# First modulation tiles by one-column fp32 matmuls on TensorE in an eight-core macaron block

## The chip, the cores and the metric

One Trainium2 chip, eight cores, one program on each. Core c computes the 128 output tokens that start at 128·c, and needs the 512 tokens before them as well, so each core works on T = 640 tokens. The metric is the device time in microseconds of the slowest core. Nothing is exchanged between the cores.

## The reference, cut to what matters

```
mod = silu(c) @ w_ada + b_ada                 # 9 * 1024 columns: shift, scale, gate of three sub-layers
h = rms_norm(x, g) * (1 + scale0) + shift0
x = x + 0.5 * (1 + gate0) * swiglu(h, w_ffn1_in, w_ffn1_out)
h = rms_norm(x, g) * (1 + scale1) + shift1
x = x + (1 + gate1) * hybrid_mixer(h, ...)     # attention over 9 chunks of 64, short convolution
h = rms_norm(x, g) * (1 + scale2) + shift2
x = x + 0.5 * (1 + gate2) * swiglu(h, w_ffn2_in, w_ffn2_out)
x = rms_norm(x, g_final)
```

The case is about the first line for the shift and scale of the first sub-layer, and about the h that they make.

## The kernel before, in words

x is held transposed, with the model's 1024 channels as eight rows k of 128 partitions by 640 tokens. Every large product is made of three fp32r matmuls: an operand is split into a high part, which ScalarE makes by a cast, and a low part, the difference, which VectorE or GpSimd makes (`product`, L1458 to L1464, gives high·high, high·low and low·high). So each weight block passes ScalarE (`split_hi`, L651) and VectorE (`split_lo`, L961; L537 on GpSimd for the blocks in `POOL_LOW`, L118) before TensorE can use it, and each row of h does too.

The program is written by hand, a list for each engine with semaphores between them. SyncE issues the loads in order (L484 to L510): x by rows, small, the row of c spread over 128 partitions, then modulation tiles (`load_ada`, 512 KB each, six slots) mixed with weight chunks (`load_chunk`). A modulation tile holds for 128 output columns the 1024 numbers of w_ada. `ADA` (L144) sets the order: scale and shift of row 0, then of row 4, of row 1 and so on (`K_ORDER`), 16 tiles in all for the first sub-layer.

The first stage is this. ScalarE squares the eight rows of x (L665), VectorE adds them (L1020), TensorE sums over partitions by one-column matmuls (L1527), VectorE makes the variance, GpSimd the power -0.5 (L518), and TensorE spreads it over the partitions (L1477, the pair `pair[3]`). The even tiles (scale) are multiplied with silu(c) and summed by one VectorE instruction (`ada_sum`, L973); of the odd ones (shift) VectorE takes the first, and for the seven others GpSimd multiplies (`shift_product`, L550) and ScalarE sums (`shift_total`, L702 and L704). For a row VectorE then makes x · scale · rstd (`first_scaled`, L1037), ScalarE adds the shift in place (L681) and casts the high half in two parts (L684), and VectorE subtracts for the low half (`first_low`, L1044).

TensorE follows with `first_units` (L1533): a unit (i, j) is the contribution of row number i, in that order of rows, to output block j, six matmuls of 128x320. Four units of a row fill the four PSUM pairs, which hold gate and up of the first two hidden tiles, G = 0 and 1. The order is (0,0) (0,1) (1,0) (1,1) (0,2) (0,3) (1,2) (1,3), then rows 2 to 7 with j = 0 to 3.

GpSimd also makes half of the window sums of h (L566) as soon as rows are there; they are used in the units from G = 4 on, and VectorE makes the other half inside G = 1 (L1156). After the first stage TensorE takes G = 2 and 3 (96 matmuls each), then the down product of that part. ScalarE's list there is silu of G = 0, four splits, the cast of hidden tile 0 (L785, it waits for four window sums by GpSimd, since the hidden tiles lie where h was), silu of G = 1, four splits, hidden tile 1 (which waits for all eight) and so on.

## Time and profile before

| what | us |
|---|---|
| median of 2 runs | 774.5 (773.5 to 775.5) |
| the profiled execution | 773.17 |
| its span on the slowest core, 3 | 771.3 |
| spans of the other cores | 759.2 to 764.9 |
| TensorE busy | 690.5 (90%) |
| VectorE busy | 593.1 (77%) |
| ScalarE busy | 337.3 (44%) |
| GpSimd busy | 289.0 (37%) |

The profile is of core 3. The 1.9 us between the span and the execution's own time lie around the first and the last instruction. A busy TensorE is not a TensorE at its peak: its clock has two levels, and the same matmul takes about twice as long from start to start at the lower one. The stage that the change touches is the first tenth of the span, and the shares of the whole span say nothing of it.

### The profile page before, as it was taken

What the parts mean: (1) busy time and instruction counts of PE and PEld (TensorE: products, weight loads), DVE (VectorE), ACT (ScalarE), POOL (GpSimd) and SP (SyncE); (2) the same over time, 40 slices, a digit from 0 to 9 for tenths busy, and PEclk for the clock granted to TensorE, in tenths of its full rate; (3) what the DMA queues carried; (4) which work ended last, traced back from release to release, by engine and by line L of the source; (5) the groups of instructions that cost most, each with busy time, mean ns of one, the idle gap of its engine ahead of it and who ended that gap; (6) DMA issues with size and microseconds to landing.
All of it is one profiled execution on the core that took longest, in us unless ns stands there. A gap on an engine that the chain in (4) does not pass through costs nothing.

```text
span 771.3 us, 10672 instructions; the slowest of 8 cores (759.2 to 771.3 us)
## 1 busy us (share of the span) xinstructions
PE 690.5 (90%) x4059; PEld 636.3 (82%) x4059; DVE 593.1 (77%) x779; ACT 337.3 (44%) x541; POOL 289.0 (37%) x174
## 2 busy tenths in 40 slices
PE   1467989898999899998899999999999999799994
PEld 1367989798999899998899989998888777588873
DVE  3898899778768877988767977568536767899975
ACT  4545432244312433143341335255526434588772
POOL 0466253345123623346242441242017615234333
PEclk9989999899999999999999999999999988799997
DMA  8763644523636243542354434319633426799990
GB/s 279 267 209 115 183 146 143 179 94 109 191 112 215 84 164 127 191 148 83 141 167 156 155 121 166 135 31 322 215 105 113 160 83 224 253 314 343 326 337 28
DMA packets 37635, 133.72 MB, mean 173 GB/s; under 512 B 4401, under 2 KB 4401, under 8 KB 37456
## 3 DMA queue, kind: packets, MB, share of 16 engines
q1 hardware_dynamic: 29232, 103.15, 39.9%
q10 hardware_dynamic: 8064, 29.36, 11.3%
q8 instruction: 32, 0.52, 0.3%
q0 software_dynamic: 288, 0.52, 0.2%
q14 instruction: 19, 0.16, 0.1%
HBM read 131.97 MB, written 0.52 MB: 172 GB/s over the span
## 4 chain that ended last, share of the span: by engine, by line
PE 47%; DVE 29%; issue 8%; DMA 8%; ACT 4%; POOL 3%; ACTq 0%; SPq 0%; POOLq 0%; DVEq 0%
PE pair L1462 42%; DVE w_lo L967 11%; DVE ada_ring L973 5%; DMA ada_ring<-w_ada 4%; DMA raw<-weights 3%; ACT w_hi L658 2%; DVE h_f L1037 2%; POOL w_lo L537 2%; DVE ub L1111 2%; PE pair L1723 1%; DMA x<-xw 1%; DVE sil L1149 1%; DVE x L1173 1%; DVE op_lo L1160 1%; PE pair L1740 1%
## 5 line engine op out<-in xcount | busy, mean ns | idle before, releaser
L967 DVE TENSOR_TENSOR w_lo<-raw,w_hi 128x512 fp32r<-128x512 f32 (+1 forms) x195 | 222.9, 1159 | 68.4 <-ACT w_hi L658 68.1
L658 ACT CAST w_hi<-raw 128x512 fp32r<-128x512 f32 (+1 forms) x212 | 171.0, 819 | 139.5 <-PE pair L1462 108.3
L1462 PE MATMUL pair<-op_hi,w_hi 128*128 128x320 f32 x600 | 190.8, 318 | 38.3 <-DVE ub L1111 15.3
L1462 PE MATMUL pair<-op_lo,w_hi 128*128 128x320 f32 x600 | 187.6, 313 | 0.0
L1462 PE MATMUL pair<-op_hi,w_lo 128*128 128x320 f32 x600 | 187.6, 313 | 0.0
L1462 PEld LDWEIGHTS pair<-op_hi,w_hi 128*128 128x128 f32 x600 | 114.5, 191 | 45.9 <-DVE ub L1111 20.4
L1462 PEld LDWEIGHTS pair<-op_lo,w_hi 128*128 128x128 f32 x600 | 114.8, 191 | 0.0
L1462 PEld LDWEIGHTS pair<-op_hi,w_lo 128*128 128x128 f32 x600 | 114.6, 191 | 0.0
L1462 PE MATMUL pair<-hid_hi,w_hi 128*128 128x320 f32 (+2 forms) x352 | 110.0, 313 | 3.6 <-DVE hid_lo L1165 2.3
L582 POOL TENSOR_TENSOR wsum<-raw 128x512 f32<-128x512 f32 x36 | 64.1, 1780 | 125.9 <-DVE w_lo L967 105.3
L1462 PE MATMUL pair<-hid_hi,w_lo 128*128 128x320 f32 (+2 forms) x352 | 109.3, 311 | 0.0
L1462 PE MATMUL pair<-hid_lo,w_hi 128*128 128x320 f32 (+2 forms) x352 | 109.3, 310 | 0.0
L1462 PE MATMUL pair<-w_hi,h_hi 128*128 128x512 f32 x216 | 87.0, 403 | 5.3 <-DVE h_lo L1398 4.8
L973 DVE CUSTOM_DVE_ANT_0 ada_ring<-ada_ring,s_row 128x1024 f32<-128x1024 f32 x60 | 78.5, 1309 | 10.6 <-DMA ada_ring<-w_ada 10.6
L1462 PE MATMUL pair<-w_lo,h_hi 128*128 128x512 f32 x216 | 85.2, 395 | 0.0
L1462 PE MATMUL pair<-w_hi,h_lo 128*128 128x512 f32 x216 | 85.2, 395 | 0.0
L658 ACT CAST w_hi<-wsum 128x512 fp32r<-128x512 f32 x72 | 44.2, 616 | 77.2 <-PE pair L1462 56.0
L967 DVE TENSOR_TENSOR w_lo<-wsum,w_hi 128x512 fp32r<-128x512 f32 x72 | 67.4, 939 | 11.9 <-ACT w_hi L658 11.9
L537 POOL TENSOR_TENSOR w_lo<-raw,w_hi 128x1024 fp32r<-128x1024 f32 (+1 forms) x17 | 45.7, 2694 | 71.8 <-ACT w_hi L658 71.8
L1462 PEld LDWEIGHTS pair<-hid_hi,w_hi 128*128 128x128 f32 x352 | 66.8, 190 | 4.5 <-DVE hid_lo L1165 2.8
L595 POOL TENSOR_TENSOR hid_lo<-sil,hid_hi 128x640 fp32r<-128x640 f32 x17 | 28.1, 1654 | 107.8 <-ACT hid_hi L785 107.8
L1462 PEld LDWEIGHTS pair<-hid_lo,w_hi 128*128 128x128 f32 x352 | 66.8, 190 | 0.0
(196 smaller groups left out, 1001.5 us busy)
## 6 DMA issues: line engine op xcount, KB each, us to landing
raw<-weights SPq DMA_DIRECT2D x164, 512.0 KB, 5.4
ada_ring<-w_ada ACTq DMA_DIRECT2D x56, 512.0 KB, 3.9
ada<-w_ada SPq DMA_DIRECT2D x10, 512.0 KB, 7.4
ada_ring<-w_ada SPq DMA_DIRECT2D x6, 512.0 KB, 11.2
x<-xw SPq DMA_DIRECT2D x8, 320.0 KB, 7.9
...
```

The lines of the kernel that those rows point to most:

```text
L537: nc.gpsimd.tensor_tensor(lo, source(n), hi.bitcast(F32), ALU.subtract).then_inc(lo_pool, 1)
L582: nc.gpsimd.tensor_tensor(dst, x0, x1, f).then_inc(wsum_done, 1)
L595: nc.gpsimd.tensor_tensor(hid_lo[g][:], sil[G % 2][:], hid_hi[g][:].bitcast(F32), ALU.subtract).then_inc(hid_ready, 1)
L658: nc.scalar.copy(block_part(w_hi, n, 0, width(n)), source(n)).then_inc(hi_done, 1)
L967: nc.vector.tensor_tensor(lo, source(n), hi.bitcast(F32), ALU.subtract).then_inc(lo_dve, 1)
L973: nc.vector.tensor_tensor_reduce(out=w, in0=w, in1=s_row[:], scale=1.0, scalar=0.0, op0=ALU.mult, op1=ALU.add, accum_out=mod[:, f:f + 1]). ...
L1037: nc.vector.scalar_tensor_tensor(h_f[:, k * T:(k + 1) * T], xk(k), mcol(0, SCALE, k), r, ALU.mult, ALU.mult)\
L1111: nc.vector.tensor_tensor(dst, a, c, ALU.add).then_inc(comb_done, 1)
L1149: nc.vector.tensor_tensor(gate[:], gate[:], up[:], ALU.mult).then_inc(hid_done, 1)
L1160: nc.vector.tensor_tensor(op(op_lo, name, 0, OPW), op(op_f, name, 0, OPW), op(op_hi, name, 0, OPW).bitcast(F32), ALU.subtract).then_inc(t_ ...
L1173: nc.vector.scalar_tensor_tensor(xm, both(down_pair(p, m)), mcol(0, GATE, m), xm, ALU.mult, ALU.add)\
L1462: mm = nc.tensor.matmul(dst, a, b, start=first and i == 0, stop=read_between or (last and i == 2), skip_group_check=read_between)
```

## The change: what it does

- Ten of the 16 tiles (all eight scale tiles and the first two shift tiles; `PE_ADA`) are stored the other way round in memory and computed on TensorE: `ada_product` is eight fp32 matmuls with the 128x128 tile as weights and one column of silu(c) as the moving operand. `first_ada(i)` makes the scale of row i (and for i < 2 its shift) in a spare column of PSUM bank 4 or 5. They are placed between the units.
- VectorE reads them from PSUM (`first_mod`), and sums the six other shift tiles itself (`first_shift`). GpSimd multiplies no tile, and ScalarE sums none. Blocks 5 and 7 are split by VectorE. 
- A unit (i, 2) with i > 0 writes the bank in which the scales stand and so waits for VectorE's read of the next scale (`mod_read`).
- ScalarE makes the high half directly from x · scale · rstd with the shift as bias (`first_high`), and the shifted h itself later (`shifted_h`). VectorE's low half adds the shift on its way.
- GpSimd and VectorE make window sums only when all eight rows of h are shifted (`hf_done`, 8).
- small, with c as eight more columns, is loaded first, x in four transfers with 5,120-byte rows (before: eight with 2,560), and the spread row of c after the second weight chunk. Its silu comes after row 1's high half, and the silu of the columns ahead of the squares.

```diff
-POOL_LOW = {5, 7, MO + RING, F2, F2 + 1, F2 + 2} | {down2_chunk(c) for c in range(NC2)}
+POOL_LOW = {MO + RING, F2, F2 + 1, F2 + 2} | {down2_chunk(c) for c in range(NC2)}
+PE_ADA = [t for t in range(ADA_START) if t < 4 or t % 2 == 0]
...
-            for k in range(KD):
-                sp.dma_start(xk(k), xw[k]).then_inc(x_in[k], 16)
             sp.dma_start(sm[:], small[:, :]).then_inc(small_in, 16)
+            for i in range(KD // 2):
+                sp.dma_start(x[:, 2 * i * T:2 * (i + 1) * T], xw[:, 2 * i * T:2 * (i + 1) * T]).then_inc(x_in[i], 16)
...
             power(0, 0, TT)
-            pool.wait_ge(sc_done, 1)
-            shift_product(1)
-            shift_product(2)
-            low(5)
-            low(7)
-            for k in range(3, KD):
-                shift_product(k)
-
+            pool.wait_ge(hf_done, KD)
             for i in range(KH // 2):
-                pool.wait_ge(hf_done, 2 * i + 2)
...
-            def first_h(i):
+            def first_high(i):
+
+                k = K_ORDER[i]
+                act.wait_ge(shift_done, i + 1)
+                act.wait_ge(hf_mul, i + 1)
+                for e in range(2):
+                    nc.scalar.activation(h_operand(k, e)[0], hf(k, e), ACT.Identity, bias=mcol(0, SHIFT, k))\
+                        .then_inc(op_hi_done, 1)
...
+            def first_mod(i, g_bank):
+
+                k = K_ORDER[i]
+                f = mod_col(0, SCALE, k)
+                dve.wait_ge(*ada_of(2 * i + (i < 2)))
+                nc.vector.scalar_tensor_tensor(mod[:, f:f + 1], g_bank[:, HALF + i:HALF + i + 1],
+                                               sm[:, SM_GN + k:SM_GN + k + 1], gb[:, k:k + 1], ALU.mult, ALU.add)\
+                    .then_inc(mod_read, 1)
...
+            def ada_product(t, dst, clear):
+
+                w, ready = ada_slot(t)
+                pe.wait_ge(*ready)
+                for kk in range(KD):
+                    mm = nc.tensor.matmul(dst, w[:, kk * P:(kk + 1) * P], sm[:, SM_C + kk:SM_C + kk + 1],
+                                          start=clear and kk == 0, stop=kk == KD - 1, skip_group_check=True)
+                mm.then_inc(gemv_done, 1)
...
+                if j == 2 and i:
+                    pe.wait_ge(mod_read, min(i + 2, KD))
...
+            pe.wait_ge(ccol_done, 1)
+            first_ada(0, bank[4])
+            spread_rstd(0, 0, TT, pair[3])
+            first_units(0, 0)
+            first_ada(1, bank[5])
+            first_units(0, 1)
+            first_units(1, 0)
+            first_units(1, 1)
+            first_units(0, 2)
+            first_ada(2, bank[5])
+            first_units(0, 3)
+            first_units(1, 2)
+            first_ada(3, bank[5])
+            first_units(1, 3)
             for i in range(2, KD):
                 for j in range(4):
                     mm = first_units(i, j)
                     if i == KD - 1:
                         mm.then_inc(chunk_done, 2)
+                    elif j == 2 and i + 2 < KD:
+                        first_ada(i + 2, bank[5])
```

TensorE before, from the spread of the reciprocal root (L1477) to the start of the second unit:

```order
L1477 MATMUL pair<-ident,rinv 128x128 [waits pow_done]
L1477 MATMUL pair<-ident,rinv 128x128 x4
L1462 MATMUL pair<-op_hi,w_hi 128x320 [waits lo_dve,op_ready]
L1462 MATMUL pair<-op_lo,w_hi 128x320
L1462 MATMUL pair<-op_hi,w_lo 128x320
L1462 MATMUL pair<-b_hi,w_hi 128x320
L1462 MATMUL pair<-b_lo,w_hi 128x320
L1462 MATMUL pair<-b_hi,w_lo 128x320
L1462 MATMUL pair<-op_hi,w_hi 128x320 [waits lo_dve,op_ready]
```

TensorE now, at the same place (L1539 is `ada_product`, L1481 the spread, L1466 a unit's matmul); eight more L1539, of the first tile, stand ahead of it, behind the statistics:

```order
L1539 MATMUL pair<-sm,ada_ring 128x1 [waits ada_in1]
L1539 MATMUL pair<-sm,ada_ring 128x1 x7
L1481 MATMUL pair<-ident,rinv 128x128 [waits pow_done]
L1481 MATMUL pair<-ident,rinv 128x128 x4
L1466 MATMUL pair<-op_hi,w_hi 128x320 [waits lo_dve,op_ready]
L1466 MATMUL pair<-op_lo,w_hi 128x320
L1466 MATMUL pair<-op_hi,w_lo 128x320
L1466 MATMUL pair<-b_hi,w_hi 128x320
L1466 MATMUL pair<-b_lo,w_hi 128x320
L1466 MATMUL pair<-b_hi,w_lo 128x320
L1539 MATMUL pair<-sm,ada_86 128x1 [waits ada_in2]
L1539 MATMUL pair<-sm,ada_86 128x1 x7
```

Two tiles (16 one-column matmuls) now stand ahead of the spread, and two more between unit (0,0) and unit (0,1).

GpSimd before, from the power on:

```order
L518 TENSOR_TENSOR rinv<-var,mhalf 128x5 [waits var_done]
L550 TENSOR_TENSOR ada_87<-ada_87,s_row 128x1024 [waits ada_in3,sc_done]
L550 TENSOR_TENSOR ada_89<-ada_89,s_row 128x1024 [waits ada_in5]
L537 TENSOR_TENSOR w_lo<-raw,w_hi 128x512 [waits hi_done] x2
L550 TENSOR_TENSOR ada_ring<-ada_ring,s_row 128x1024 [waits ada_in1]
L550 TENSOR_TENSOR ada_87<-ada_87,s_row 128x1024 [waits ada_in3]
L550 TENSOR_TENSOR ada_89<-ada_89,s_row 128x1024 [waits ada_in5]
L550 TENSOR_TENSOR ada_ring<-ada_ring,s_row 128x1024 [waits ada_in1]
L550 TENSOR_TENSOR ada_87<-ada_87,s_row 128x1024 [waits ada_in3]
L566 TENSOR_TENSOR op_f<-h_f 128x320 [waits hf_done]
```

GpSimd now, from the power to the second hidden tile:

```order
L524 TENSOR_TENSOR rinv<-var,mhalf 128x5 [waits var_done]
L557 TENSOR_TENSOR op_f<-h_f 128x320 [waits hf_done]
L557 TENSOR_TENSOR op_f<-h_f,op_f 128x320 [waits t_pool]
L557 TENSOR_TENSOR op_f<-h_f 128x320
L557 TENSOR_TENSOR op_f<-h_f,op_f 128x320 [waits t_pool]
L557 TENSOR_TENSOR op_f<-h_f 128x320
L557 TENSOR_TENSOR op_f<-h_f,op_f 128x320 [waits t_pool]
L557 TENSOR_TENSOR op_f<-h_f 128x320
L557 TENSOR_TENSOR op_f<-h_f,op_f 128x320 [waits t_pool]
L586 TENSOR_TENSOR hid_lo_58<-sil_72,hid_hi_53 128x640 [waits hid_hi_done,hf_done]
```

Nine instructions are gone from GpSimd, and the eight window sums start in one piece behind the last row of h.

## Rows read from the trace of the kernel before

**Rows 1.** Spans and granted clock of the cores, the slowest and the fastest
```profile
core 1: 759.2 us, clock 0.986
...
core 3: 771.3 us, clock 0.970
```

**Rows 2.** Waits of TensorE, 0 to 115 us: sum, times, longest
```profile
PE pair L1462 <- DVE b_lo L1044: 13.2, 3, 6.3
PE pair L1462 <- DVE w_lo L967: 4.7, 2, 3.0
PE pair L1462 <- DVE op_lo L1044: 2.7, 1, 2.7
```

**Rows 3.** The chain that ended last, 60 to 92 us: start, duration, what
```profile
69.78 21.63 PE pair L1462 x144
91.44 0.82 DVE sil L1118
```

**Rows 4.** Timeline: start, duration, instructions [idle before, releaser]
```profile
22.53 0.88 DVE L1037 SCALAR_TENSOR_TENSOR h_f<-x,mod,pair 128x640 f32<-128x640 f32 x1 [0.94 <-PE pair L1477]
...
28.85 2.35 POOL L550 TENSOR_TENSOR ada<-ada,s_row 128x1024 f32<-128x1024 f32 x1 [2.63 <-DMA ada<-w_ada]
...
29.00 2.87 DVE L1037 SCALAR_TENSOR_TENSOR h_f<-x,mod,rstd 128x640 f32<-128x640 f32 x1
```

**Rows 5.** Line L1527 (duration in ns, first and last start), and the timeline behind it
```profile
L1527 PE MATMUL pair<-ones,acc x10: 343/352/352, 16.3 to 18.2; 128*128 128x1 f32 x10
...
21.09 1.32 PE L1477 MATMUL pair<-ident,rinv 128*128 128x128 f32 x5 [2.56 <-POOL rinv L518]
```

**Rows 6.** TensorE's timeline around the next one-column matmuls, then two windows (busy, granted clock)
```profile
505.47 0.80 PE L1485 MATMUL pair<-ones,acc 128*128 128x1 f32 x6 [0.65 <-POOL acc L525]
506.13 0.81 PE L1489 MATMUL pair<-ones,sq 128*128 128x1 f32 x6
506.80 0.36 PE L1462 MATMUL pair<-hid_hi,w_hi 128*128 128x256 f32 x1
...
505.00:508.00 3.00, 2.53 (x19) 0.87 0.00 0
508.00:511.00 3.00, 3.00 (x17) 0.56 0.01 3
```

**Rows 7.** TensorE's timeline in the first stage
```profile
48.88 0.64 PE L1462 MATMUL pair<-op_hi,w_hi 128*128 128x320 f32 x1 [6.28 <-DVE b_lo L1044]
...
52.52 0.47 PE L1462 MATMUL pair<-op_lo,w_hi 128*128 128x320 f32 x1
52.78 0.47 PE L1462 MATMUL pair<-op_hi,w_lo 128*128 128x320 f32 x1
...
61.22 0.31 PE L1462 MATMUL pair<-b_lo,w_hi 128*128 128x320 f32 x1
61.37 0.31 PE L1462 MATMUL pair<-b_hi,w_lo 128*128 128x320 f32 x1
```

**Rows 8.** Timeline: the last square of x
```profile
14.53 0.74 ACT L665 ACTIVATE sq<-x 128x640 f32<-128x640 f32 x1 [0.72 <-DMA x<-xw]
```

**Rows 9.** Timeline: a tile's sum, half of a row's high and low part
```profile
49.55 1.21 DVE L973 CUSTOM_DVE_ANT_0 ada<-ada,s_row 128x1024 f32<-128x1024 f32 x1
...
55.91 0.46 ACT L684 CAST op_hi<-h_f 128x320 fp32r<-128x320 f32 x1
...
56.81 0.48 DVE L1044 TENSOR_TENSOR b_lo<-h_f,b_hi 128x320 fp32r<-128x320 f32 x1
```

**Rows 10.** Behind the first stage: GpSimd's first window sum and first hidden tile, VectorE's G = 2
```profile
59.53 1.46 POOL L566 TENSOR_TENSOR op_f<-h_f 128x320 f32<-128x320 f32 x1
...
69.46 1.00 POOL L566 TENSOR_TENSOR op_f<-h_f,op_f 128x320 f32<-128x320 f32 x1
...
78.26 2.01 POOL L595 TENSOR_TENSOR hid_lo<-sil,hid_hi 128x640 fp32r<-128x640 f32 x1 [7.80 <-ACT hid_hi L785]
...
91.44 0.82 DVE L1118 TENSOR_TENSOR sil<-pair,sil 128x640 f32<-128x640 f32 x1 [2.27 <-PE pair L1462]
```

More of the change, by code:

```diff
@@ L298, in build @@
                                                         ("small_in", "crow_in", "rows_in", "gf_in", "mask_in", "bias_in"))
-        x_in = [sem(f"x_in{k}") for k in range(KD)]
+        x_in = [sem(f"x_in{k}") for k in range(KD // 2)]
         raw_in = [sem(f"raw_in{i}") for i in range(RAW)]
@@ L482, in load_ada @@
                 sp.dma_start(w, w_ada[ADA[t]]).then_inc(loaded_sem, 16)
-            for k in range(KD):
-                sp.dma_start(xk(k), xw[k]).then_inc(x_in[k], 16)
             sp.dma_start(sm[:], small[:, :]).then_inc(small_in, 16)
+            for i in range(KD // 2):
+                sp.dma_start(x[:, 2 * i * T:2 * (i + 1) * T], xw[:, 2 * i * T:2 * (i + 1) * T]).then_inc(x_in[i], 16)
+            load_ada(0)
+            load_ada(1)
+            load_chunk(0)
+            load_ada(2)
+            load_ada(3)
+            load_chunk(1)
             sp.dma_start(s_row[:], bass.AP(c_row.tensor, 0, [[0, P], [1, D]])).then_inc(crow_in, 16)
-            for t in range(ADA_SLOTS):
-                load_ada(t)
-                if t in (1, 3):
-                    load_chunk(t // 2)
             load_chunk(2)
+            load_ada(4)
             load_chunk(3)
+            load_ada(5)
             for t in range(ADA_SLOTS, ADA_START):
@@ L696, in spread @@
                 nc.scalar.copy(rstd[:, cols], src).then_inc(rstd_done, 1)
[L698 to L705 removed]
+            act.wait_ge(small_in, 16)
+            c_col = sm[:, SM_C:SM_C + KD]
+            nc.scalar.activation(c_col, c_col, ACT.Silu).then_inc(ccol_done, 1)
             for k in range(KD):
                 square(k)
[L709 removed]
+            split_hi(0)
+            split_hi(1)
+            first_high(0)
+            spread(0, slice(0, T), pair[3][:, 0:T], hf_mul, 1)
+            split_hi(2)
+            split_hi(3)
+            first_high(1)
             act.wait_ge(crow_in, 16)
             nc.scalar.activation(s_row[:], s_row[:], ACT.Silu).then_inc(sc_done, 1)
[L712 to L719 removed]
+            for n in (4, 5, 6):
                 split_hi(n)
[L721 to L722 removed]
+            shifted_h(0)
+            shifted_h(1)
+            first_high(2)
             split_hi(7)
[L724 removed]
             for i in range(3, KD):
[L726 to L728 removed]
+                first_high(i)
+                shifted_h(i - 1)
+            shifted_h(KD - 1)
+            act.wait_ge(*ada_of(ADA_START - 2))
+            act.wait_ge(*ada_of(ADA_START - 1))
             split_hi(8)
@@ L1528, in _, with first_ada @@
             mm.then_inc(stat_mm, 1)
-            spread_rstd(0, 0, TT, pair[3])
+            def ada_product(t, dst, clear):
[5 more added lines that the diff above has]
+                mm.then_inc(gemv_done, 1)
+            def first_ada(i, g_bank):
+                ada_product(2 * i, g_bank[:, HALF + i:HALF + i + 1], i < 2)
+                if i < 2:
+                    ada_product(2 * i + 1, g_bank[:, HALF + KD:HALF + KD + 1], False)
             def first_units(i, j):
@@ L1901 @@
     cols = lambda a: a.reshape(-1, P).T
+    w_ada = g["w_ada"][0].T.reshape(9 * KD, P, D).copy()
+    for t in PE_ADA:
+        f = ADA[t]
+        w_ada[f] = g["w_ada"][0][:, f * P:(f + 1) * P].reshape(KD, P, P).transpose(1, 0, 2).reshape(P, D)
     two = lambda a: np.concatenate([a.reshape(-1), a.reshape(-1)]).reshape(P, 1)
@@ L1920 @@
         feeds.append({
-            "xw": xT[:, core * OWN:core * OWN + T].reshape(KD, P, T),
+            "xw": xT[:, core * OWN:core * OWN + T].reshape(KD, P, T).transpose(1, 0, 2).reshape(P, KD * T),
             "small": np.concatenate([cols(g["b_ada"][0]), cols(g["g_norm"][0]), two(g["q_norm_g"][0]),
-                                     two(g["k_norm_g"][0]), keep], axis=1),
+                                     two(g["k_norm_g"][0]), keep, cols(g["c"][0])], axis=1),
             "mask": np.where(near & there, 0.0, NEG).astype(np.float32),
```

104 lines of the change are left out of this document (39 added, 65 removed).

## The prediction

> **What bounds the kernel now.** I read four views in this order. The spans of the cores first: the slowest, core 3, has 771.3 us at a mean granted clock of 0.970, the fastest 759.2 at 0.986 [rows 1], so the clock alone makes cores differ by more than many an edit. Then TensorE's waits up to 115 us: 13.2 us for the low halves of h (once 6.3 us), 4.7 for weight blocks' low halves, 2.7 once more for a row [rows 2], besides 2.6 for GpSimd's power [rows 5]. So TensorE waits for VectorE. Then the chain: from 69.78 us, when row number 6 is ready, it is TensorE alone for 144 matmuls (rows 6 and 7 and all of G = 2), until VectorE takes G = 2's product at 91.44 [rows 3]. Hence the first stage's value is read at one point: where TensorE's last unit ends. At 24 matmuls of 0.147 us a row, 48 from 69.78 end at 76.9 us. Whatever moves this point moves all that follows, unless VectorE's slack behind it (2.27 us idle before 91.44, [rows 10]) is used up as well. Last the timeline, for why VectorE is late: x · scale · rstd takes 0.88 us at 22.53, but 2.87 at 29.00, while a GpSimd multiplication runs from 28.85 to 31.20 [rows 4]. That is 2 us lost for one instruction, and six instructions of VectorE are stretched so, by 1 to 2.7 us, up to 60 us.
>
> **What the change removes.** GpSimd's seven multiplications and two splits, and with them those stalls; ScalarE's seven sums; nine sums on VectorE become six. VectorE's work for a row is then a tile sum of 1.2 us with 0.2 for its read and bias, two low parts of 0.4 us (0.48 with their overlap), x · scale · rstd of 0.8 and 0.2 for the scale: about 3.4 us [rows 4, 9]. It no longer bounds.
>
> **What it adds, step by step.** A tile on TensorE is eight fp32 matmuls with one column. The trace has such matmuls in two places. At 16.3 us each matmul leaves two records, ten start from 16.3 to 18.2, 0.213 us apart [rows 5], so a tile of 16 costs 3.4 us. At 505.47 they are 0.11 us apart (twelve records in 1.33 us, from 505.47 to 506.80), so a tile costs 1.8 us [rows 6]. Those are the two levels, 1.2 and 2.4 GHz: the 128x320 matmuls too are 0.267 us apart up to 52.78 and 0.147 at 61.22 [rows 7]. Which price holds early on is the step that I have to choose. After 0.65 us of idling and 1.33 us of one-column matmuls at 505 to 507 the clock fell, and it stood at 0.87 over 505 to 508 and 0.56 over 508 to 511 us, with TensorE busy throughout the latter [rows 6]. So this work did not keep the clock up, and I take the low level for the first four tiles, the high one for the six behind them, which stand between dense units.
>
> The Trainium skill ("TensorE: Matmul & The Clock Gate", Part 1) says that the clock is released by sustained activity of the engine. Taken at its word it lets the unbroken one-column work from the statistics on bring the full clock, and it is the rival B below; rows 6 speak against it, and no row here shows a long stretch of such work.
>
> First unit. x: the last row lands at 14.53 [rows 8]; the last transfer is now two rows, which adds one square of 0.74 us, and longer rows and an earlier last issue (small alone is ahead) may bring it up to 2 us forward. Between +0.75 and -1.3 I take -0.35, so the statistics start at 15.9 and end at 18.2. Two tiles at 3.4 end at 25.0, the spread takes 1.3 [rows 5]: 26.3. VectorE does the two scalars after 25.0 and two splits, x · scale · rstd is done at 27.5, ScalarE's first half 0.46 later, the second low part at 28.9. Before, the first unit began at 27.6: +1.3 us, since 6.8 us of tiles stand where TensorE waited 2.6 for the power.
>
> Rows 0 and 1. Unit (0,0) at the low level is 1.6 us, to 30.5. The next two tiles: 37.3. Unit (0,1): 38.9. Row 1 (two scalars 0.4, 0.8, high 0.9, low 0.9) is ready at 40.1. Then (1,0), (1,1), (0,2), in which the clock should rise as it did between 48.88 and 53 [rows 7]: 44.0. A tile 1.8, two units 1.8, a tile 1.8, one unit 0.9: 50.2. Row 2 needs a split and a tile's sum on VectorE behind its product, and is ready at about 51.4.
>
> Rows 2 to 7. 144 matmuls at 0.147 are 21.2 us and four tiles at 1.8 are 7.1: 28.3 us, to 79.7. A row with a tile takes TensorE 5.3 us and VectorE 3.4, so TensorE never waits here; the new wait for the read of the next scale (behind it stands the rest of TensorE's list) costs nothing, as VectorE reads it right after the low half that TensorE needs anyway. Before, row 2 began at 48.88 [rows 7] and the stage ended at 76.9. **The stage ends 2.6 to 2.8 us later; I take 2.7.** The gain on VectorE is real but is paid for by TensorE: 10 tiles are some 24 us of work on the engine that is the kernel's bound.
>
> Loads. Tile t waits for tile t - 6's product; in this schedule each is asked for over 6 us before use, and chunk 4 is asked for after row 4's shift, 25 us before its split. I cost them at nothing; if that cover goes, tile sums on VectorE, which has 1.9 us to spare a row, are late first.
>
> Behind the stage. The eight window sums on GpSimd took 10.9 us from 59.53 to 70.46 and were over before TensorE's end [rows 10]; now they start when the last row is shifted, about 75.4, and the first four hold ScalarE's cast of hidden tile 0, behind which stands silu of G = 1, for which VectorE waits and then TensorE's G = 3. Four sums end at 80.9, the cast at 81.6, silu at 82.3, VectorE's product at 83.1, 3.4 us behind the stage's end; G = 3 needs it 14 us behind the end. VectorE has its four splits to make until 82.1 anyway and an idle of 2.27 us later, so I take 0.2, with 0 and 3.2 as bounds (3.2 if its own sums and the splits are held up by GpSimd's second four and hidden tile 0).
>
> The skill ("SBUF — State Buffer", Who interferes with whom) has GpSimd and VectorE exclude each other when both read two operands from SBUF. By that the moved sums would cost VectorE nothing while it waits, and up to their whole length later; this is the upper bound's mechanism, and rows 4 show it once.
>
> **Sum.** 2.7 + 0.2 = 2.9 us on 773.2, the profiled execution's own time, gives 776.1. The median of the runs is 1.3 above that execution, so 777.4, said as 777.5. All later stages shift with it, for the chain shows nothing there that starts by the clock on the wall.
>
> **The rivals.**
> A, the forecast: 774 to 783. Its own spread is one fall of the clock in rows 2 to 7 (rows at the low level cost up to 3 us more) and the 3 us of the window sums.
> B, not slower: the one-column matmuls run at the full clock from the second tile on. Then the first four tiles cost 1.8 each, the first unit starts at 26.3, row 1's units at 33.8, row 2's at 42.5, and the stage ends at 70.8, 6.1 us earlier than before; VectorE follows, its own work being short. 773.2 - 6.1 + 1.3 + 0.2 = 768.6. For it: TensorE is busy without a break. Against it: rows 6. It decides from the point where the first tile's 16 records come under 3 us.
> C, slower by over 2%: the clock falls again at the tiles between the units. After the fall at 507 the low level lasted 3.4 us (the shortfalls 0.13 and 0.44 of two windows of 3 us, over a half, [rows 6]); each fall costs 1.7 us on the units and, where a tile falls into it, 1.6 on that, 3.3 in all, and six tiles could bring four to six falls: 13 to 20 us more, 791 to 798. For it: light stretches of 2 us dropped the clock at 507. Against: here the stretch is 1.8 us, and TensorE's idling of 1.7 to 2.7 us in the stage did not drop it (the next fall came only in the 6.3 us wait of rows 7).
> D: the cover behind the stage is gone and one fall comes with it: 2.7 + 3.2 + 3.3 + 774.5 = 783.7.
>
> **How the numbers follow.** A 0.56, B 0.23, C 0.07, D 0.14. The likeliest is 777.5. The range has to reach down over B and up over D, with x's and the loads' bounds of 1 to 2 us: 766.5 to 787, which leaves out C and the tails of B. A's own range is 774 to 783. About 2% (15.5 us) is what a measurement can tell from no change here. Faster by more than that needs under 759, twice B's gain: 0.03. Slower by more, over 790, is C and a little of D: 0.08. The rest, 0.89, is within.
>
> **What would show each step.** Right: the one-column matmuls of `ada_product` with 160 records, the first 64 about 0.21 us apart and the rest 0.11; TensorE's first unit at 28 to 30 us, its longest wait for VectorE under 2.5 us once row 2 has begun; the last unit's end at 78 to 81; no VectorE instruction of row work over 1.2 us before 75 us; the four first window sums done by 82. Wrong: a first tile that takes 1.8 us (B); a granted clock of 0.5 in stretches between 45 and 75 us (C); VectorE's product of G = 2 over 15 us behind the last unit's end, or ScalarE's first hidden tile over 5 us behind it (D); a wait of TensorE for a tile's DMA, which no case here has.

## The result and the profile after

The changed kernel takes 779.4 us (median of 40 runs) against 774.3 (39 runs). The ratio is 1.0084, 95% interval 1.0065 to 1.0103: 6.5 us slower, where 3.0 were forecast. The direction and the place were right, 780.8 lies in the range, and the size was under half of what it is. In some executions the cores of one die run at a lower clock and take longer: the ratios leave these out, the medians hold them, and e8's profiled one below is of this kind, though all its eight cores end the stage within 1.1 us of each other. The profiled execution took 777.1 us.

All rows of after are of its slowest core, number 5, where no other is named. The spans of the fastest and the slowest core, against [rows 1]:

```profile
core 2: 767.6 us, clock 0.984
...
core 5: 775.3 us, clock 0.982
```

TensorE's waits up to 115 us, against [rows 2]:

```profile
PE pair L1531 <- DVE acc L1023: 17.0, 1, 17.0
PE pair L1466 <- DVE b_lo L1047: 4.0, 2, 2.9
PE pair L1466 <- DVE op_lo L1047: 1.1, 1, 1.1
```

Behind the wait for x, the waits for VectorE have gone from 20.6 us to 5.1, and the 2.6 us for GpSimd's power are gone. TensorE's timeline (start, duration, what) shows what stands in their place. The columns are those of [rows 7]:

```profile
16.98 2.27 PE L1531 MATMUL pair<-ones,acc 128*128 128x1 f32 x10 [16.98 <-DVE acc L1023]
19.10 6.97 PE L1539 MATMUL pair<-sm,ada_ring 128*128 128x1 f32 x32
25.93 1.31 PE L1481 MATMUL pair<-ident,rinv 128*128 128x128 f32 x5
30.14 0.64 PE L1466 MATMUL pair<-op_hi,w_hi 128*128 128x320 f32 x1 [2.90 <-DVE b_lo L1047]
...
46.63 2.08 PE L1539 MATMUL pair<-sm,ada 128*128 128x1 f32 x16
...
50.42 1.84 PE L1539 MATMUL pair<-sm,ada_ring 128*128 128x1 f32 x16
...
54.55 0.63 PE L1466 MATMUL pair<-op_hi,w_hi 128*128 128x320 f32 x1 [1.06 <-DVE b_lo L1047]
54.98 0.47 PE L1466 MATMUL pair<-op_lo,w_hi 128*128 128x320 f32 x1
...
58.56 1.84 PE L1539 MATMUL pair<-sm,ada 128*128 128x1 f32 x16
```

In this core two tiles at the low level are 6.97 us, the later ones 1.84 each, both as predicted. What was not predicted is the row at 54.55: TensorE waits again for row 2, and its matmuls are 0.27 us apart. The windows (busy TensorE, its load, VectorE, ScalarE, GpSimd; granted clock; DMA) say the same:

```profile
48.00:51.00 3.00, 3.00 (x25) 3.00 (x25) 1.10 (x2) 1.01 (x3) 0.00 (x0) 1.00 0.15 22
51.00:54.00 3.00, 2.37 (x18) 2.05 (x17) 2.42 (x6) 0.51 (x2) 0.00 (x0) 0.99 0.88 326
54.00:57.00 3.00, 2.45 (x9) 2.45 (x10) 2.93 (x8) 1.36 (x3) 0.00 (x0) 0.50 0.85 251
57.00:60.00 3.00, 3.00 (x25) 3.00 (x23) 0.81 (x2) 0.37 (x1) 0.00 (x0) 0.94 0.25 102
```

The granted clock is at its lower level, 1.2 GHz, for about 3 us. (Early in the span the column reads 1.00 whatever the level: up to the first fall, here at 54, the matmuls' distance has to tell it.)

The cores differ in this. Seven have such a fall, which begins between 50.8 and 54.0 us. In core 1 the clock had not come up at all before 59.8: its tiles 4 and 6 took 3.41 us each.

```profile
45.12 3.41 PE L1539 MATMUL pair<-sm,ada 128*128 128x1 f32 x16
...
51.74 3.41 PE L1539 MATMUL pair<-sm,ada_ring 128*128 128x1 f32 x16
```

In core 2 the fall comes at 50.8 us, ahead of the wait for row 2. TensorE is busy for the whole microsecond from 51 to 52, with unit (1,3), and waits only after that:

```profile
50.00:51.00 1.00, 0.87 (x7) 0.82 (x7) 1.00 (x2) 0.00 (x0) 0.00 (x0) 0.92 0.76 303
51.00:52.00 1.00, 1.00 (x5) 0.73 (x3) 0.97 (x4) 0.00 (x0) 0.00 (x0) 0.50 0.05 21
52.00:53.00 1.00, 0.47 (x2) 0.34 (x2) 0.96 (x4) 0.00 (x0) 0.00 (x0) 0.50 0.63 102
```

VectorE's timeline ahead of row 2 (core 5 again) shows who was late, and that its own instructions are short now (0.89 us for x · scale · rstd, where [rows 4] have 2.87):

```profile
38.77 0.22 DVE L986 SCALAR_TENSOR_TENSOR mod<-pair,sm,gb 128x1 f32<-128x1 f32 x1 [7.46 <-PE pair L1539]
...
48.75 0.22 DVE L986 SCALAR_TENSOR_TENSOR mod<-pair,sm,gb 128x1 f32<-128x1 f32 x1 [3.02 <-PE pair L1539]
49.01 0.89 DVE L1040 SCALAR_TENSOR_TENSOR h_f<-x,mod,rstd 128x640 f32<-128x640 f32 x1
51.54 0.69 DVE L958 TENSOR_TENSOR w_lo<-raw,w_hi 128x512 fp32r<-128x512 f32 x1 [1.65 <-ACT w_hi L649]
52.15 1.22 DVE L964 CUSTOM_DVE_ANT_0 ada_ring<-ada_ring,s_row 128x1024 f32<-128x1024 f32 x1
...
53.49 0.55 DVE L1047 SCALAR_TENSOR_TENSOR op_lo<-h_f,mod,op_hi 128x320 fp32r<-128x320 f32 x1
```

ScalarE had the second of row 2's high parts done at 51.00:

```profile
50.45 0.55 ACT L672 ACTIVATE b_hi<-h_f,mod 128x320 fp32r<-128x320 f32 x1
```

VectorE idles 7.46 us for a product of TensorE ahead of row 1, and 3.02 for tile 4's ahead of row 2. Then it idles 1.65 us for block 7's high half. Row 2's low parts start 2.5 us behind its high parts, since that split and the sum of tile 7 (the shift of row 3, which row 2 does not need) stand ahead of them in VectorE's list. So the roles have turned: the faster VectorE waits for tiles on TensorE.

I compare kernels by marks, each read from the timeline of every core, in us, mean of the eight cores. "Stage end" is the start of G = 2; "window operands" is the first of their low parts on VectorE; the last column is the time of the profiled execution, with the ratio to the kernel before where one was measured.

| kernel | statistics | first unit | row 2 | row 3 | stage end | window operands | time (ratio) |
|---|---|---|---|---|---|---|---|
| before | 15.9 | 27.7 | 49.3 | 54.9 | 76.7 | 96.9 | 773.2 |
| after | 16.4 | 29.6 | 54.0 | 62.0 | 85.3 | 106.5 | 777.1 (1.0084) |
| e1 | 16.0 | 29.1 | 53.0 | 60.9 | 84.2 | 105.4 | 779.4 |
| e2 | 16.5 | 29.6 | 53.5 | 60.7 | 83.8 | 104.0 | 776.0 |
| e3 | 16.6 | 24.6 | 40.7 | 45.3 | 63.6 | 84.7 | 753.7 (0.979) |
| e4 | 17.3 | 26.4 | 50.3 | 58.2 | 81.3 | 102.4 | 773.4 |
| e6 | 17.4 | 27.3 | 48.3 | 56.1 | 79.0 | 100.2 | 779.7 (0.9995) |
| e7 | 16.2 | 25.4 | 40.4 | 45.0 | 67.1 | 88.8 | 772.0 (0.985) |
| e8 | 16.2 | 25.5 | 41.2 | 44.7 | 65.8 | 87.0 | 766.9 (0.979) |
| e9 | 16.8 | 29.9 | 53.9 | 61.4 | 84.5 | 105.7 | 783.1 (1.0009) |
| e10 | 16.6 | 29.7 | 52.2 | 57.8 | 80.7 | 102.1 | 784.4 |
| e11 | 16.5 | 29.7 | 54.8 | 60.7 | 83.6 | 104.9 | 789.0 |
| e12 | 15.7 | 25.1 | 44.7 | 48.7 | 70.5 | 90.9 | 774.1 (0.980) |

The kernel before had medians of 770.4 beside e1 to e4, 781.1 beside e6 to e9 and 782.6 beside e10 to e12, so whole times are compared only within these groups, and the stage by its marks. Each row of the table is one execution. Its cores differ, mostly by how their clock fell: in the changed kernel they end the stage at 83.2 to 88.6 us. A difference of 1 us between two means of the stage's end can be chance.

### The profile page after: what moved, and what is told of

It reads as the page before. It is cut to its first block, busy times and chain, and to the rows that moved or that the text cites. A ratio compares the mean times of both kernels' runs of the same rounds, so it can differ in the third digit from the quotient of the medians.

```text
span 775.3 us, 10967 instructions; the slowest of 8 cores (767.6 to 775.3 us)
## 1 busy us (share of the span) xinstructions
PE 708.3 (91%) x4219; PEld 656.6 (85%) x4219; DVE 572.8 (74%) x782; ACT 327.0 (42%) x520; POOL 263.5 (34%) x165
## 4 chain that ended last, share of the span: by engine, by line
PE 51%; DVE 24%; DMA 9%; issue 8%; ACT 4%; POOL 2%; ACTq 1%; SPq 0%; POOLq 0%; DVEq 0%
PE pair L1466 44%; DVE w_lo L958 11%; DMA raw<-weights 4%; DMA ada_ring<-w_ada 4%; DVE ada_ring L964 3%; PE pair L1539 3%; ACT w_hi L649 2%; DMA x<-xw 2%; DVE ub L1114 1%; PE pair L1753 1%; POOL w_lo L543 1%; DVE sil L1152 1%; DVE op_lo L1164 1%; DVE x L1177 1%; PE pair L1770 1%
## 5 line engine op out<-in xcount | busy, mean ns | idle before, releaser
L958 DVE TENSOR_TENSOR w_lo<-raw,w_hi 128x512 fp32r<-128x512 f32 (+1 forms) x197 | 226.1, 1165 | 74.1 <-ACT w_hi L649 73.9
L1466 PE MATMUL pair<-op_hi,w_hi 128*128 128x320 f32 x600 | 191.0, 318 | 23.7 <-DVE ub L1114 15.9
L1466 PE MATMUL pair<-op_hi,w_lo 128*128 128x320 f32 x600 | 187.3, 312 | 0.0
L1466 PE MATMUL pair<-op_lo,w_hi 128*128 128x320 f32 x600 | 187.3, 312 | 0.0
L1466 PEld LDWEIGHTS pair<-op_hi,w_hi 128*128 128x128 f32 x600 | 114.2, 190 | 30.6 <-DVE ub L1114 21.3
L1466 PE MATMUL pair<-hid_hi,w_hi 128*128 128x320 f32 (+2 forms) x352 | 110.0, 312 | 6.4 <-DVE hid_lo L1169 4.0
L1466 PEld LDWEIGHTS pair<-op_lo,w_hi 128*128 128x128 f32 x600 | 114.6, 191 | 0.0
L1466 PEld LDWEIGHTS pair<-op_hi,w_lo 128*128 128x128 f32 x600 | 114.4, 191 | 0.0
L1466 PE MATMUL pair<-hid_lo,w_hi 128*128 128x320 f32 (+2 forms) x352 | 109.4, 311 | 0.0
L1466 PE MATMUL pair<-hid_hi,w_lo 128*128 128x320 f32 (+2 forms) x352 | 109.4, 311 | 0.0
L573 POOL TENSOR_TENSOR wsum<-raw 128x512 f32<-128x512 f32 x36 | 65.1, 1809 | 130.2 <-DVE w_lo L958 106.5
L1466 PE MATMUL pair<-w_hi,h_hi 128*128 128x512 f32 x216 | 86.6, 401 | 4.8 <-DVE h_lo L1402 4.8
L1466 PE MATMUL pair<-w_hi,h_lo 128*128 128x512 f32 x216 | 85.2, 394 | 0.0
L1466 PE MATMUL pair<-w_lo,h_hi 128*128 128x512 f32 x216 | 85.1, 394 | 0.0
L964 DVE CUSTOM_DVE_ANT_0 ada_ring<-ada_ring,s_row 128x1024 f32<-128x1024 f32 x58 | 75.1, 1295 | 10.4 <-DMA ada_ring<-w_ada 10.4
L1466 PEld LDWEIGHTS pair<-hid_hi,w_hi 128*128 128x128 f32 x352 | 66.8, 190 | 7.2 <-DVE hid_lo L1169 4.5
L1466 PEld LDWEIGHTS pair<-hid_lo,w_hi 128*128 128x128 f32 x352 | 66.7, 190 | 0.0
L1466 PEld LDWEIGHTS pair<-hid_hi,w_lo 128*128 128x128 f32 x352 | 66.7, 190 | 0.0
L543 POOL TENSOR_TENSOR w_lo<-raw,w_hi 128x1024 fp32r<-128x1024 f32 x15 | 41.2, 2755 | 65.9 <-ACT w_hi L649 65.9
```

Of the source, the lines that this page charges most:

```text
L543: nc.gpsimd.tensor_tensor(lo, source(n), hi.bitcast(F32), ALU.subtract).then_inc(lo_pool, 1)
L573: nc.gpsimd.tensor_tensor(dst, x0, x1, f).then_inc(wsum_done, 1)
L958: nc.vector.tensor_tensor(lo, source(n), hi.bitcast(F32), ALU.subtract).then_inc(lo_dve, 1)
L964: nc.vector.tensor_tensor_reduce(out=w, in0=w, in1=s_row[:], scale=1.0, scalar=0.0, op0=ALU.mult, op1=ALU.add, accum_out=mod[:, f:f + 1]). ...
L1466: mm = nc.tensor.matmul(dst, a, b, start=first and i == 0, stop=read_between or (last and i == 2), skip_group_check=read_between)
```

## The experiments

Edits are against the changed kernel, where nothing else is said.

**e1: x in eight transfers again.**

```diff
-            for i in range(KD // 2):
-                sp.dma_start(x[:, 2 * i * T:2 * (i + 1) * T], xw[:, 2 * i * T:2 * (i + 1) * T]).then_inc(x_in[i], 16)
+            for k in range(KD):
+                sp.dma_start(xk(k), xw[:, k * T:(k + 1) * T]).then_inc(x_in[k], 16)
```

> The changed kernel with x loaded in eight transfers of one row (2,560-byte rows) again, all else as changed. In the changed kernel the statistics start at 16.4 us (mean of the cores), before at 15.9. Theory T (the extra time lies in the tiles on TensorE and in the low clock around them): the statistics start 0.4 to 0.8 us earlier, since the last square no longer waits behind its pair's first, and the stage's end moves by that alone, from 85.3 to about 84.7. Rival X (x's pairs are the main loss): over 2 us at both marks. If longer rows load faster by more than a square costs, the statistics start later instead.

The statistics start at 15.95, 0.48 us earlier, and the stage ends at 84.23, 1.06 earlier, of which the 0.6 us beyond the statistics lie within the spread of the cores. So the longer rows brought nothing forward and the pairing costs half a microsecond: the last transfer is followed by two squares in one piece (1.36 us in after) and not by one of 0.74.

**e2: the window sums as in the kernel before.** GpSimd starts them as each pair of rows is there, not behind the last.

```diff
-            pool.wait_ge(hf_done, KD)
             for i in range(KH // 2):
+                pool.wait_ge(hf_done, 2 * i + 2)
```

> The changed kernel with GpSimd's window sums started as soon as rows 2i and 2i+1 are shifted, as before. Marks: VectorE's first low part of the window operands comes 21.2 us behind the first stage's end in the changed kernel and 20.2 before. Theory T: this distance falls by about 1 us, and the stage's own end stays within 0.5 us of 85.3, since VectorE has idle time there and TensorE bounds. Rival W (the sums that moved are the main loss): 3 us or more at the second mark. A third way: the sums now stretch VectorE's rows again and the stage ends over 1 us later.

From the stage's end to the window operands it is 20.16 us, against 21.19 in after and 20.16 before. The whole 1.0 us behind the stage is the late start of these sums. The timeline of VectorE, after and then e2, shows where it is lost; the four splits at 83.50 are those at 82.05:

```profile
83.50 4.54 DVE L958 TENSOR_TENSOR w_lo<-raw,w_hi 128x512 fp32r<-128x512 f32 x4
```

```profile
82.05 2.49 DVE L958 TENSOR_TENSOR w_lo<-raw,w_hi 128x512 fp32r<-128x512 f32 x4
```

In after GpSimd's sums run from 80.13 to 90.1 beside them. Beside no GpSimd they take 0.62 us each, beside it 1.13. One expectation was missed: the stage itself ended 1.5 us earlier than in after (83.8), where at most 0.5 was expected; 0.5 of it lie ahead of row 2 and 0.8 between rows 2 and 3, where the clock falls, and no run separates this from chance.

**e3: one matmul in eight.** Each tile on TensorE is one matmul in place of eight, so seven eighths of these products are left out; the rest is as it was.

```diff
-                for kk in range(KD):
-                    mm = nc.tensor.matmul(dst, w[:, kk * P:(kk + 1) * P], sm[:, SM_C + kk:SM_C + kk + 1],
-                                          start=clear and kk == 0, stop=kk == KD - 1, skip_group_check=True)
+                mm = nc.tensor.matmul(dst, w[:, 0:P], sm[:, SM_C:SM_C + 1], start=clear, stop=True, skip_group_check=True)
```

> The changed kernel with one of the eight one-column matmuls of each tile (seven of eight terms of the ten modulation columns are left out), all loads, waits and places kept. Theory T: 3.0 us of each of the first four tiles and 1.6 us of each later one go, and with them the falls of the clock between rows 1 and 3. The first unit starts near 24.5 instead of 29.6 us, bound then by the power and the spread; row 2 near 43; the stage ends at 66 to 72 us instead of 85.3, and the run is 12 to 18 us faster than the changed kernel, so 6 to 11 faster than before (ratio 0.986 to 0.992 to before). Rivals X or W: the stage ends within 5 us of 85.3, and the ratio to before stays over 1.0.

The stage ends at 63.6, 21.7 us earlier. Seven eighths of four tiles at 3.4 and six at 1.84 are 11.9 + 9.7 = 21.6 us. The totals agree, the parts do not. Up to the first unit 5.0 us came back of 6.0 for two tiles, and from there to row 2 8.3 of 9.2 for four, as TensorE then waited for the power (0.76 us in core 5) and for a split (1.69). From row 2 to row 3 it was 3.4 us for a tile of 1.6: the rest is the clock, which fell for a shorter time or not at all. Behind row 3 it was 5.0 for 4.8. So the tiles lie on the path in nearly their full length, and the fall of the clock is a part of what they cost. From row 2 on VectorE, which I had expected to take over part way, does not bound. The stage's end was expected at 66 to 72 us and the ratio at 0.986 to 0.992: the gain was larger.

**e4: dense work ahead.** Nine fp32 matmuls of 128x512 on TensorE while it waits for x.

```diff
+            pe.wait_ge(x_in[0], 16)
+            for _ in range(9):
+                nc.tensor.matmul(bank[0][:], ident[:], x[:, 0:BANK], start=True, stop=True)
```

> The changed kernel with nine fp32 matmuls of 128x512 put on TensorE ahead of the statistics, while it waits for x (their result is overwritten). They should bring TensorE to the high clock before the one-column work. Theory T (one-column work neither raises the clock nor holds it): the first tiles start at records 0.11 us apart and fall to 0.21 within the four tiles; from there on all is as without. Rival B of the prediction (one-column work keeps a clock that is up): all 64 records of the four first tiles 0.11 us apart, row 2 some 7 us earlier. If the fp32 matmuls do not raise the clock at all, nothing changes and the run says nothing.

The first tile now takes 1.9 us in every core and the second 1.9 to 2.6, since in four cores the clock fell within it, at 20.0 to 21.7 us. The next two are back at 3.4. The windows of core 5 (columns as above):

```profile
18.00:21.00 3.00, 3.00 (x28) 2.86 (x26) 0.17 (x1) 1.14 (x2) 1.20 (x1) 1.00 1.04 337
21.00:24.00 3.00, 2.48 (x22) 2.24 (x22) 1.08 (x4) 0.00 (x0) 0.00 (x0) 0.93 0.79 246
24.00:27.00 3.00, 0.05 (x1) 0.05 (x1) 2.21 (x4) 1.71 (x4) 0.00 (x0) 0.50 0.88 229
27.00:30.00 3.00, 3.00 (x13) 3.00 (x14) 0.69 (x1) 0.92 (x2) 0.00 (x0) 0.50 1.00 350
30.00:33.00 3.00, 3.00 (x15) 3.00 (x16) 0.00 (x0) 0.00 (x0) 0.00 (x0) 0.50 1.00 386
33.00:36.00 3.00, 3.00 (x14) 3.00 (x15) 0.42 (x3) 0.00 (x0) 0.00 (x0) 0.50 0.86 332
```

The dense work had raised the clock, and it fell at about 23.6 us, behind two tiles and the spread. Then from 28.7 to 35.6 us TensorE is busy without a break with two tiles, and the granted clock stays at 0.50. This one-column work did not raise the clock. Nor did the better start help at row 2: the fall is there in all eight cores, between 47.3 and 51.8 us.

**e9: tile 6 summed by VectorE. e10: tile 4 in its place.** The open point was the low stretch at row 2. e9 takes away the tile ahead of the wait, e10 the one ahead of that.

```diff
-PE_ADA = [t for t in range(ADA_START) if t < 4 or t % 2 == 0]
+PE_ADA = [t for t in range(ADA_START) if t < 4 or t % 2 == 0 and t != 6]
...
+            ada_sum(6)
...
-            first_ada(3, bank[5])
```

> The changed kernel with one tile moved: the scale tile of row 3 (tile 6) is summed by VectorE in its 3 us of idling before row 2, instead of the one-column matmuls between units (1,2) and (1,3). In the changed kernel the clock is low over rows 2 to 3 in all eight cores, and rows 2 to the stage's end take 31.3 us (mean) instead of the 28.3 that four tiles and 144 matmuls give at the high clock. Theory C1 (two tiles so near each other, with a wait behind them, drop the clock): the low stretch goes in at least six cores; 1.8 us of the tile and some 3 us of the clock go, and the stage ends at 79.5 to 81.5 instead of 85.3; ratio to before 1.001 to 1.005. Rival C2 (the clock falls there whatever the tiles, by the wait for row 2): only the tile's 1.8 us go, stage's end 83 to 84, ratio 1.005 to 1.008.

```diff
+PE_ADA = [t for t in range(ADA_START) if t < 4 or t % 2 == 0 and t != 4]
...
+            ada_sum(4)
             first_shift(2)
...
-            first_ada(2, bank[5])
```

> The changed kernel with tile 4 (scale of row 2) summed by VectorE ahead of tile 5, and tile 6 left on TensorE. Open is why the clock is low again between 50 and 58 us in all eight cores although it had come up in row 1. Theory T: it is tile 4, one-column work at the very start of the high stretch. Then with tile 4 gone the six units of row 1 and rows 0's third and fourth run through, tile 6's records are 0.11 us apart and row 3 is ready 5.3 to 5.6 us behind row 2 in most cores (7 to 10 in the changed kernel). Theory U: it is the light stretch of tile 6 with the wait for row 2 behind it. Then row 2 to row 3 stays at 7 us or more, as it did where tile 6 was the one moved away. Row 2 itself is ready at about the same time by either, 53 to 54 us, as it waits for VectorE, which has one sum more (1.2 us) against a product that it need not wait for.

In e9 row 3 follows row 2 by 7.7 to 10.0 us in six of eight cores (5.4 and 6.1 in the others), as in after (6.7 to 10.0). The clock falls in seven cores; in core 5, the one with 5.4, it had not come up before 54.3. Row 2 is no earlier, since VectorE's work is in the tile's place, and the stage's end moves by 0.8 us for a tile of 1.8. It ends at 84.5, just outside what either theory said. The ratio, 1.0009 (0.9979 to 1.0038), is lower than a stage that ends 7.8 us later than before would give. The changed kernel was not run beside it, and no run explains this. In e10 it is 5.4 us in seven cores, 6.9 in one, and the stage ends at 80.7, 4.6 us earlier than in after, for one tile fewer. Windows of core 1 of e10:

```profile
48.00:51.00 3.00, 2.78 (x23) 2.52 (x22) 2.28 (x5) 0.65 (x2) 0.00 (x0) 1.00 0.20 74
51.00:54.00 3.00, 2.30 (x16) 2.31 (x17) 2.93 (x8) 1.21 (x3) 0.00 (x0) 1.00 0.89 329
```

There TensorE idled 1.11 us for a weight block at 46, ran tile 6 at 47.96, idled 0.91 us for row 2, and the clock stayed up. In core 0 it fell at 52.6 all the same. One expectation was off: row 2 was ready 1.8 us earlier than in after and not at the same time, probably because VectorE could sum tile 4 while it had nothing else.

**e11: the wait filled.** Twelve matmuls of 128x192 ahead of row 2, into columns that nothing reads.

```diff
             first_units(1, 3)
+            for _ in range(12):
+                nc.tensor.matmul(bank[0][:, HALF:BANK], part(w_hi, 0, 0, P), h_operand(K_ORDER[0], 0)[0][:, 0:BANK - HALF],
+                                 start=False, stop=False, skip_group_check=True)
```

> The changed kernel with twelve matmuls of 128x192 more on TensorE behind the last unit of row 1, into columns that nothing reads: about 1.1 us of dense work at the high clock where TensorE waits 1.06 us for row 2. If the wait is what lets the clock fall (theory U), row 2 to row 3 comes down from 8.0 to 5.3 to 5.6 us in most cores, and the stage's end is about 2 us earlier than 85.3. If the one-column tiles before it are (theory T), the stretch stays at 7 to 8 us and the stage ends at 85 to 86.5.

Row 2 to row 3 comes down to 5.3 to 6.3 us, and the stage ends at 83.6, 1.7 us earlier. Read alone these are theory U's numbers. But the fill did not run at the high level: 2.16 to 2.71 us in the eight cores, where 12 matmuls at 192/320 of the 0.147 us of a unit's would be 1.06. Its timeline and windows in core 2:

```profile
52.15 2.58 PE L1574 MATMUL pair<-op_hi,w_hi 128*128 128x192 f32 x12
```

```profile
51.00:52.00 1.00, 0.87 (x6) 0.83 (x6) 1.00 (x2) 0.00 (x0) 0.00 (x0) 1.00 0.55 221
52.00:53.00 1.00, 1.00 (x8) 1.00 (x7) 0.96 (x5) 0.00 (x0) 0.00 (x0) 0.64 0.59 53
53.00:54.00 1.00, 1.00 (x7) 1.00 (x6) 0.96 (x3) 0.00 (x0) 0.00 (x0) 0.50 0.56 193
54.00:55.00 1.00, 1.00 (x6) 1.00 (x6) 1.00 (x2) 0.54 (x2) 0.00 (x0) 0.50 1.03 418
```

The clock fell with TensorE busy, and the fill took a part of the low stretch on itself. So the wait for row 2 is not what lets it fall, as core 2 of the changed kernel showed too; with e10 that leaves theory T, the tiles ahead. The wait does bear on how long the clock stays down. In core 2 it is low from 52.3 to 55.7 us here, and from 50.8 to 57.7 in after.

**e6: the first tiles in TensorE's waits.** Tile 0 stands ahead of the statistics (its load goes ahead of x, and x in eight rows again), tile 1 ahead of the spread, tile 2 behind the spread, where TensorE waits for the first unit, and tile 3 between units (0,0) and (0,1).

```diff
+            ada_product(0, bank[4][:, HALF:HALF + 1], True)
             pe.wait_ge(acc_done, 7)
...
-            first_ada(0, bank[4])
+            ada_product(1, bank[4][:, HALF + KD:HALF + KD + 1], False)
             spread_rstd(0, 0, TT, pair[3])
+            ada_product(2, bank[5][:, HALF + 1:HALF + 2], True)
             first_units(0, 0)
-            first_ada(1, bank[5])
+            ada_product(3, bank[5][:, HALF + KD:HALF + KD + 1], False)
             first_units(0, 1)
```

> The changed kernel with the first four tiles moved to where TensorE waits: tile 0 ahead of the statistics (it is loaded ahead of x, which goes in rows again), tile 1 while GpSimd makes the power, tile 2 behind the spread while row 0 is made, tile 3 behind unit (0,0). Theory T: x lands about 1.5 us later, so the statistics start near 17.5; but 3.4 us of tile 0 and most of tile 1 and 2 leave the path. First unit at 27 to 28.5 instead of 29.6, row 2 at 48 to 50 instead of 54.0, stage's end 79 to 82 instead of 85.3, ratio to before 1.000 to 1.005. If the loads are late instead (rival), TensorE waits for tile 2 or 3 and the stage ends at 84 or more.

The stage ends at 79.0, 6.3 us earlier than in after and still 2.3 later than before; the ratio is 0.9995 (0.9959 to 1.0030). The low stretch is still there, row 2 to row 3 takes 7.8 us.

**e7 and e8: GpSimd out, and the tiles on VectorE.** Both keep GpSimd out of the stage and the high half made directly, and load x in eight rows. In both the spread row of c is loaded and put through silu earlier, and VectorE makes a row's two sums ahead of its splits. e7 sums all sixteen tiles on VectorE, e8 thirteen, and TensorE has tiles 6, 10 and 14. A part of e8's edit:

```diff
-PE_ADA = [t for t in range(ADA_START) if t < 4 or t % 2 == 0]
+PE_ADA = [6, 10, 14]
+DVE_ADA = [0, 1, 2, 3, 4, 5, 7, 9, 8, 11, 13, 12, 15]
...
+                if 2 * i in DVE_ADA:
+                    ada_sum(2 * i)
```

> GpSimd stays out of the stage as in the change, but no tile goes to TensorE: VectorE sums all 16 tiles (1.3 us each), with the row of silu(c) and x loaded as before the change. By the durations of the changed kernel VectorE has 16 x 1.3 for tiles, 8 x 2.1 for rows, 8 x 0.65 for blocks and 16 x 0.2 for scalars, some 46 us without a stall from 18 us on: 62 to 65 us for the last row, and TensorE ends the stage 4 us behind it. Theory T, with the gain of GpSimd's going put at 10 us and more: stage's end at 66 to 70 us instead of 76.7 before and 85.3 now, the run 6 to 10 us faster than before (ratio 0.987 to 0.992). Rival P (GpSimd's help was worth its stalls, so that taking it out gains nothing by itself): stage's end at 75 or later, ratio 0.998 or more.

> As e7, but three scale tiles (6, 10 and 14) are multiplied on TensorE, which by then waits for VectorE in each row. VectorE has 3.9 us less to do, TensorE 5.4 more. If VectorE is the bound of e7 by its durations, the stage ends 2 to 4 us earlier than in e7; if the one-column matmuls drop the clock in the waits around them, it ends at the same time or up to 3 us later.

e7's stage ends at 67.1 and its ratio is 0.985 (0.980 to 0.989); e8's at 65.8 with 0.979 (0.976 to 0.982): faster than both kernels. e8's stage ends 1.3 us earlier than e7's, where 2 to 4 were expected. e8's waits of TensorE up to 70 us, core 5:

```profile
PE pair L1468 <- DVE b_lo L1047: 3.2, 1, 3.2
PE pair L1468 <- DVE w_lo L959: 3.0, 2, 2.3
PE pair L1483 <- POOL rinv L525: 2.7, 1, 2.7
```

None of them is for a row behind the first, and no tile ran at the low level.

**e12: e8 with the early window sums of e2.** The edit is e2's, against e8.

> The kernel with GpSimd out of the stage and thirteen of the sixteen tiles summed on VectorE, with the window sums on GpSimd started as each pair of rows is there, as in the kernel before, in place of behind the last row. In the changed kernel that start gave 1.0 us between the stage's end and VectorE's first low part of the window operands (21.18 to 20.17), which arrived whole at the first score matmul. In this kernel that distance is 21.17 as well. By the theory that the late start costs there what it costs in the changed kernel: 20.2 us, 1.0 us less in all, a ratio to the kernel before 0.13% under 0.9791, which these rounds can hardly tell apart. The rival is that early sums bring GpSimd back beside VectorE's rows, where the kernel before loses time, and VectorE now has more of them: the stage's end moves back by 1 us or more from 65.8 and the gain is lost.

The rival holds for the stage. The distance behind it did shrink, from 21.2 to 20.5, but the stage ends 4.7 us later. The ratio is 0.980 (0.976 to 0.984), no gain, and no loss against e8's 0.979 either, as 4.7 us would be; e8 was not run beside it, and where they went is open. The timelines of core 3 say how: GpSimd, then VectorE, then TensorE:

```profile
36.41 1.31 POOL L558 TENSOR_TENSOR op_f<-h_f 128x320 f32<-128x320 f32 x1
37.79 1.20 POOL L558 TENSOR_TENSOR op_f<-h_f,op_f 128x320 f32<-128x320 f32 x1
```

```profile
35.65 1.35 DVE L959 TENSOR_TENSOR w_lo<-raw,w_hi 128x512 fp32r<-128x512 f32 x1
...
38.19 1.89 DVE L965 CUSTOM_DVE_ANT_0 ada_ring<-ada_ring,s_row 128x1024 f32<-128x1024 f32 x1
```

```profile
37.14 0.50 PE L1468 MATMUL pair<-op_hi,w_hi 128*128 128x320 f32 x1 [2.17 <-DVE w_lo L959]
37.44 0.47 PE L1468 MATMUL pair<-op_lo,w_hi 128*128 128x320 f32 x1
```

A split of 0.69 us takes 1.35 and a tile sum of 1.22 takes 1.89. TensorE waits 2.17 us for the split (1.64 in the same core of e8; the means of the eight cores are 2.6 and 1.2), and its matmuls stand at 0.27 us: the clock fell at about 37.2, as it did in seven cores, and in none of e8's. In e2 the same sums stood beside a VectorE that waited for TensorE's tiles, and cost the stage nothing.

## Why the prediction was right and wrong

**Right: what the change trades.** VectorE's instructions are short again and it no longer bounds, and the tiles' work on TensorE, which does, costs more than that brings. e3 gives their price with the clock's fall in it: 21.7 us for seven eighths of them. e7 has the other side: with GpSimd out and no tile on TensorE the stage ends 9.6 us earlier than before. e7 also makes the high half directly and loads in another order, and no run separates these from GpSimd. Both prices, 3.4 and 1.84 us a tile, came out as read from [rows 5, 6]; that only the first four tiles pay the higher one did not, as core 1 paid it six times and cores 0 and 3 five times.

**Right: the choice against rival B.** The first tile took 3.4 us. The choice rested on [rows 6], one short place; e4 shows it in a stretch of 7 us. The Trainium skill ("TensorE: Matmul & The Clock Gate", Part 1) has sustained activity release the clock. Here the measurement decides: e4's 7 us of one column to each 128x128 load did not do it.

**Wrong: the size.** The step was "**The stage ends 2.6 to 2.8 us later; I take 2.7.**" It ended 8.6 us later (76.7 to 85.3). From the predicted end of 79.7 to 85.3 the miss of 5.6 us has these terms:

- x: "Between +0.75 and -1.3 I take -0.35". The statistics start at 16.4, not 15.9. The two squares at the end cost what the sum had, and nothing was earlier; e1 puts the pairing at 0.5 us. The first unit has 0.2 more on its way to 29.6.
- Row 2: "is ready at about 51.4". From the first unit to row 2 it took 24.4 us, not 22.5: 1.9 us, by the mean of the cores. Of these, 1.1 lie ahead of tile 4. Row 1 was ready 0.3 later behind the first unit, and the units (1,0), (1,1) and (0,2) took 4.7 us and not 3.9: the clock, which "should rise as it did between 48.88 and 53", came up at 44 to 47 us in seven cores and at 59.8 in core 1. Tile 4 took 0.1 more, for core 1's 3.4. From its end to row 2 it was 6.3 us, not 5.6. That stretch holds what I had not seen: VectorE's split of block 7 waits for ScalarE, which had row 2's high part ahead of it (1.65 us idle at 51.54). In e10, with VectorE's work in another order and one tile fewer, row 2 came 1.8 us earlier.
- Rows 2 to 7: "144 matmuls at 0.147 are 21.2 us and four tiles at 1.8 are 7.1: 28.3 us". They took 31.3. The rates held, the clock didn't: row 2 to row 3 was 8.0 us in place of 5.3 (in cores 0 and 3, where the next tile took 3.4 us as well, 10.0). I had put one such fall into rival A's spread, as a chance, with 3 us as its price. It came in seven cores, and the eighth was still at the low level, so it was a term of the sum. My argument for the high level, that the tiles "stand between dense units", holds for the later rows, with one tile a row and no fall in any core, and not for tile 4, soon after the clock had risen.

**Wrong by little: behind the stage.** I took 0.2 in bounds of 0 to 3.2; it is 1.0, and e2 removes it. The mechanism is the one that I gave for the upper bound, GpSimd's sums stretching VectorE's splits. The Trainium skill ("SBUF — State Buffer", Who interferes with whom) has a VectorE instruction with two SBUF inputs contend with a GpSimd instruction that reads SBUF. The trace agrees in direction: a split takes 1.13 us beside the sums, 0.62 without.

**Rivals C and D.** C's mark, a granted clock of 0.5 between 45 and 75 us, appeared, but once in each of seven cores, not four to six times. D, the lost cover and one fall together, gave 783.7 and was near in kind: both of its parts came, the cover at a third of its price. Of its two marks neither appeared clearly: in core 5 VectorE's product of G = 2 came 15.0 us behind the stage's end, at the edge of the 15 given, and ScalarE's first hidden tile 0.6 us, not over 5.

**What stays open.** VectorE's window operands came 9.6 us later than before and the mean span grew by 7.4, so 2.2 us were given back, 0.8 of it up to the first score matmul and the rest behind. No run says by what, and "all later stages shift with it" is that much off. Nor is it shown why tile 4 lets the clock fall where later tiles do not; that the fall goes with it was tried (e10, seven cores of eight), how far from the rise a tile would be harmless was not.
